# Hybrid encoder block on eight cores: x rows issued from GpSimd's queue, the recurrence spread over three more feed-forward groups

### Which function is being tuned?

```python
def reference(x, c, ...):                      # x (16, 4096, 1024) f32
    c_act = silu(c)
    sh1, sc1, g1, sh2, sc2, g2 = split(c_act @ w_ada + b_ada, 6)
    h = x * (1 + sc1) + sh1
    aq, af, ai, ag, bq, bk, bv, bf, gates = split(h @ w_in)
    ya = hgrn2_mixer(aq, af, ai, ag, lower_bounds, hgrn_norm_w)   # gated linear recurrence, 4 heads of 128
    yb = forgetting_attention(bq, bk, bv, bf, fox_f_bias)         # causal softmax, 8 heads of 64
    gate_a, gate_b = split(sigmoid(gates), 2)
    merged = gate_a * (ya @ w_branch_a) + gate_b * (yb @ w_branch_b)
    x = layer_norm(ALPHA * x + (1 + g1) * (merged @ w_out), ln1_w, ln1_b)
    h = x * (1 + sc2) + sh2
    ffn = (silu(h @ w_ffn_gate) * (h @ w_ffn_up)) @ w_ffn_down    # hidden width 2816
    x = layer_norm(ALPHA * x + (1 + g2) * ffn, ln2_w, ln2_b)
    return x
```

### What was edited?

The four loads of x rows of each tile are issued by GpSimd and no longer by the sync engine, at the same place of the order. And the 16 items of the recurrence, spread before over the nine remaining projection units and seven feed-forward units, are spread over nine and ten.

```diff
@@ def order(NSEQ, NT)
         if not last:
             n_rest = len(rest)
-            rf = spread(rest + f, recurrence_items(i + 1), 0, n_rest + 7)
+            rf = spread(rest + f, recurrence_items(i + 1), 0, n_rest + 10)
             k = rf.index(f[0])
             L += rf[:k]
             f = rf[k:]
@@ def gpsimd_program(e)
+            elif k == "ldx":
+                i, s4 = a
+                s, t = divmod(i, NT)
+                pool.wait_ge(u.free)
+                e.dma_start(out=xres[:, s4, :], in_=x_d[s, t * 512 + s4 * 128:t * 512 + (s4 + 1) * 128, :]).then_inc(sem(T["x", i, s4]), 16)
             elif k == "out":
@@ def sync_program(e)
-            elif k == "ldx":
-                i, s4 = a
-                s, t = divmod(i, NT)
-                sp.wait_ge(u.free)
-                e.dma_start(out=xres[:, s4, :], in_=x_d[s, t * 512 + s4 * 128:t * 512 + (s4 + 1) * 128, :]).then_inc(sem(T["x", i, s4]), 16)
             elif k == "bcl":
```

### What did one profiled run look like?

How to read it: one execution, slowest core, us unless ns; L and a number is a source line. 1 busy time by engine, 2 the same in 40 slices (tenths; PEclk the granted TensorE clock), 3 DMA queues, 4 the chain that set the end, 5 groups by cost and what they waited for, 6 DMA issues and landing times.

```text
span 4574.0 us, 88867 instructions; the slowest of 8 cores (4546.1 to 4574.0 us)
## 1 busy us (share of the span) xinstructions
PE 4380.9 (96%) x30236; PEld 2083.0 (46%) x30236; DVE 2194.4 (48%) x4002; ACT 2457.0 (54%) x4084; POOL 837.2 (18%) x959
## 2 busy tenths in 40 slices
PE   7798999999999999999999999999999999999987
PEld 3343444444444444444444444444444444444443
DVE  4364644545354453542646454453635436254254
ACT  4344453554656657578424345355465674857831
POOL 1021121302012030130121213030211302113020
PEclk8899999999999999999999999999999999999999
DMA  9989746355373553633646463644636346363253
GB/s 312 297 296 323 244 127 202 133 153 181 125 209 107 156 165 100 205 114 102 217 145 213 138 208 125 199 152 128 214 112 207 116 129 203 103 194 119 94 180 129
DMA packets 212131, 786.29 MB, mean 172 GB/s; under 512 B 24122, under 2 KB 24242, under 8 KB 200436
## 3 DMA queue, kind: packets, MB, share of 16 engines
q1 hardware_dynamic: 201716, 746.72, 51.6%
q0 software_dynamic: 9984, 33.89, 2.0%
HBM read 713.40 MB, written 67.13 MB: 171 GB/s over the span
## 4 chain that ended last, share of the span: by engine, by line
PE 86%; DMA 6%; ACT 2%; issue 2%; DVE 2%; SPq 1%; POOL 0%; DVEq 0%; ACTq 0%; POOLq 0%
PE ps L1201 25%; PE ps L1210 13%; PE ps L1055 13%; PE ps L1113 9%; PE ps L1110 7%; PE ps L1233 7%; PE ps L1220 6%; PE ps L1177 3%; DMA ring<-wts_s 3%; DMA V<-wts 2%; ACT PT L1344 1%; PE ps L1192 1%; DMA wts_s<-ring 1%; SPq L1650 0%; DMA y<-xres 0%
## 5 line engine op out<-in xcount | busy, mean ns | idle before, releaser
L1344 ACT ACTIVATE PT<-ps,nb 128x512 bf16<-128x512 f32 (+3 forms) x2304 | 1314.2, 655 | 443.5 <-PE ps L1220 439.4
L1201 PE MATMUL ps<-h2T,ring 128*128 128x512 bf16 x5632 | 1292.7, 381 | 20.1 <-ACT ring L1260 11.8
L1201 PEld LDWEIGHTS ps<-h2T,ring 128*128 128x128 bf16 x5632 | 525.9, 98 | 605.3 <-issue 40.1
L1210 PE MATMUL ps<-ring,G 128*128 128x512 bf16 x2816 | 648.6, 380 | 3.7 <-ACT ring L1260 3.2
L1524 DVE SCALAR_TENSOR_TENSOR TMP<-TMP,ps 128x512 f32<-128x512 f32 x352 | 242.1, 688 | 754.1 <-ACT TMP L1336 753.9
L1113 PE MATMUL ps<-hT,ring 128*128 128x512 bf16 x2048 | 480.5, 383 | 12.4 <-DVE TMP L1504 6.2
L1609 POOL TENSOR_SCALAR rstd<-mv 128x1 f32<-128x1 f32 x128 | 61.1, 477 | 2208.1 <-DVE mv L1511 2208.1
L1055 PE MATMUL ps<-hT,ring 128*128 128x512 bf16 x2048 | 456.9, 381 | 1.3 <-ACT ring L1260 1.2
L1233 PEld LDWEIGHTS ps<-V,PT 128*128 128x128 bf16 x8448 | 291.7, 97 | 231.5 <-issue 230.2
L1504 DVE TENSOR_TENSOR TMP<-ps,bc 128x512 f32<-128x512 f32 x256 | 174.6, 682 | 460.2 <-PE ps L1210 338.8
L1210 PEld LDWEIGHTS ps<-ring,G 128*128 128x128 bf16 x2816 | 260.6, 98 | 284.3 <-issue 7.8
(11 more groups left out here) (168 smaller groups left out, 4062.0 us busy)
## 6 DMA issues: line engine op xcount, KB each, us to landing
ring<-wts_s SPq DMA_DIRECT2D x960, 512.0 KB, 4.5
KT<-wts SPq DMA_DIRECT2D x32, 1024.0 KB, 20.3
V<-wts SPq DMA_DIRECT2D x32, 1024.0 KB, 20.9
wts_s<-ring SPq DMA_DIRECT2D x64, 512.0 KB, 20.9
xres<-x SPq DMA_DIRECT2D x64, 512.0 KB, 18.5
y<-xres POOLq DMA_DIRECT2D x64, 512.0 KB, 9.9
G<-xT SPq DMA_DIRECT2D x112, 256.0 KB, 9.7
bc<-modrow SPq DMA_DIRECT2D x32, 512.0 KB, 10.1
```

The source lines that it names most:

```text
L1201: last = e.matmul(ps[u.b][:, :], lhsT=w[:, kc, (fc % 2) * 128:(fc % 2 + 1) * 128], rhs=h2T[:, kc, :], start=kc == 0, stop=kc == 7)
L1210: last = e.matmul(ps[u.b][:, :], lhsT=G[:, fc, s4 * 128:(s4 + 1) * 128], rhs=w[:, fc - 4 * g, :], start=fc == 0, stop=fc == 21)
L1344: e.activation(out=PT[:, sl + x, q0:512], in_=ps[b][:, q0:512], func=AF.Exp, bias=nb[:, kt, 2 * hp + x:2 * hp + x + 1]).then_inc(sem(u.e[x ...
```

### What were the times without the change?

| what | before |
|---|---|
| time, median of 3 runs | 4576.22 us (4575.43 to 4581.81) |
| time of the profiled execution | 4575.56 us |
| span of its slowest core (core 6) | 4574.0 us; the eight cores 4546.1 to 4574.0 us |
| mean granted TensorE clock | 0.983 on core 6; 0.986 to 0.990 on the others |
| busy, core 6 | PE 4380.9 us (96%), ACT 2457.0 us (54%), DVE 2194.4 us (48%), POOL 837.2 us (18%) |
| chain that ended last | PE 86%, DMA 6%, ACT 2%, DVE 2%, issue 2% |
| x rows | 64 loads of 512 KB from the sync queue, 18.5 us each from issue to landing (median) |
| y rows | 64 stores of 512 KB from GpSimd, 9.9 us each (median) |

### What was predicted before the run?

TensorE was taken to bound the kernel, with 4380.9 of 4574.0 us in matmuls; 10 + 4 = 14 us off 4576, less 3 us for the slowest core, gave 4565 us, range 4550 to 4581.

### Faster or slower?

Slower: a run takes 1.1% more time than it did.

| | before | changed |
|---|---|---|
| time, median | 4579.02 us (4575.43, 4576.22, 4581.81; a fourth at 5229.1 us) | 4631.68 us (4606.31, 4628.80, 4634.56, 4641.89) |
| ratio | | 1.0109, 95% interval 1.0058 to 1.0161 |
| profiled execution; slowest core | 4575.56 us; core 6, 4574.0 us | 4606.31 us; core 2, 4604.8 us |
| spans of the eight cores | 4546.1 to 4574.0 us | 4576.7 to 4604.8 us |

The change makes the kernel 1.1% slower.

A forecast was written before the change was run, and what follows sets the result against it.

The forecast's parts named there:

- a gain of 14 us less 3: Whole kernel: 10 us from ring-load waits plus 4 us before transposes, less 3 since the slowest core may lack these waits.
- strongest way to the other side: Second aff1 pass before the output step costs TensorE 1.5 us in 15 tiles, ring loads gain nothing: 4598 us; slower 0.12.
- The spread's expected gain: Before the recurrence's output transposes: more matmuls to hide behind take 4 us off TensorE's 13.9 us of waits.
- The GpSimd queue: x loads on GpSimd free the sync queue; about 10 of TensorE's 16.1 us of ring-load waits go, the rest is bandwidth.

### Why was the prediction wrong?

**What set the outcome.** The kernel became 1.1% slower through two costs, each of which shows with the other taken away. The wider spread alone costs 0.51% (17.7 us on the median core), the x loads on GpSimd's queue alone 0.37% (9.9 us on the median core); multiplied, 0.88%, inside the interval of the whole change (0.58 to 1.61%). The forecast was 4565 us (4550 to 4581), a gain of 14 us less 3; measured were 4631.7 us. Its strongest way to the other side named 4598 us by a second `aff1` pass of GpSimd ahead of the recurrence's output step; that never happened (of 64 output steps, 14 have one pass ahead and 50 none, before and after), so that this one way pointed to a slower kernel is luck.

In the two profiles the mean span of the eight cores grew by 31.5 us (4560.3 to 4591.8), and all waits of TensorE by 21.3 us (161.7 to 183.0): the score matmuls' by 16.3, those for ring loads by 10.2, while others fell. A part of the rest is clock. From 480 to 4380 us the cores' granted clock was at the lower level (1.2 GHz) for 10.2 us in the mean before and 23.0 us after; at half the rate that is an estimated 6 us more. The prediction had no term for it. With the wider spread and the attention kept in its place it was 1.2 us.

**The spread: a consequence of the edit was left out of the sum.** The prediction read the edit as moving only the recurrence's steps, further apart. But the feed-forward list with the recurrence in it is handed to `pace`, which places every piece of the attention after a cost model. With another list it chose other places: counted in units that are neither attention nor recurrence, tile 2's attention now ended 98 units after the first feed-forward unit in place of 68, tile 6's 92 in place of 111. PSUM banks are handed out in the order of that list, so a score matmul can be given the bank that a recurrence step or a feed-forward group has just used and must wait until VectorE has emptied it. The timeline of the changed kernel on core 0, VectorE and then PE (start us, us, operation, count, idle before and its releaser), shows one of these waits:

```profile
1408.78 3.64 DVE L1535 TENSOR_TENSOR PT<-PT,Ub 128x128 bf16<-128x128 bf16 x4
1412.34 0.68 DVE L1478 TENSOR_TENSOR TMP<-ps,S 128x512 f32<-128x512 f32 x1
```

```profile
1411.32 0.39 PE L1220 MATMUL ps<-QY,KT 64*128 64x512 bf16 x2
1413.16 0.39 PE L1220 MATMUL ps<-QY,KT 64*128 64x512 bf16 x2 [1.46 <-DVE TMP L1478]
```

VectorE first does four mask products of the attention (L1535, 3.64 us), only then reads the recurrence's bank (L1478), and the second pair of score matmuls stands 1.46 us until that is done. What makes VectorE late is that two of the four products are long. The timeline of the same core, VectorE's two long products and then GpSimd:

```profile
1409.13 0.85 DVE L1535 TENSOR_TENSOR PT<-PT,Ub 128x128 bf16<-128x128 bf16 x1
1409.90 2.38 DVE L1535 TENSOR_TENSOR PT<-PT,Ub 128x128 bf16<-128x128 bf16 x1
```

```profile
1408.79 1.11 POOL L1603 TENSOR_TENSOR FB<-FB,ms 128x512 f32<-128x512 f32 x1 [0.20 <-POOL ms L1599]
1409.86 2.35 POOL L1617 TENSOR_TENSOR xres<-xres,bc 128x1024 f32<-128x1024 f32 x1
```

One product runs beside GpSimd's output step and one beside its `aff1` pass, and ends when that does. Of the 512 mask products of this core, 486 took at most 0.23 us; the other 26 took 0.58 to 2.39 us, and GpSimd was at work during each of them. It was 26 on every core, and before 10 on every core. With them VectorE's busy time grew from 2195.2 to 2220.3 us (core 0). All ten long waits of the score matmuls (1.4 to 1.8 us each on this core) come within 8 us of such a pair, of about 0.9 and 2.4 us. They stand in ten of the 16 tiles and make 16.5 to 17.0 us on a core (whole change), with the 0.3 us that was there before. The prediction had looked at GpSimd's passes only for what they do to GpSimd's own next step.

The control: with the recurrence spread wider but the attention put back where it was, the ratio was 0.9999 (0.9985 to 1.0013), the wait 0.3 us and the long mask products 9 on each core; with the attention moved and the recurrence left alone, the median core took 4550.9 us, before 4556.8 us, the wait was again 0.3 us, and the long products were 4. The long waits take both side by side. The same order with the `aff1` passes elsewhere was not tried, so how much of the wait is GpSimd's doing and how much the order of the banks is not parted.

**The spread's expected gain came, and was worth nothing.** The forecast took 4 us off the waits of 13.9 us in front of the recurrence's output transposes. They fell to 9.3 us, by 4.6, so this term was about right in size. But the same spread leaves, in the second of the four chunks of a tile, only one short unit (`cum`) between the key transpose and its use, and TensorE waits 0.4 us there, 15 times, 6.5 us in all. With the attention kept in place the two sides cancel: the ratio is 0.9999.

**The GpSimd queue: the term had the wrong sign.** The forecast said that the sync queue's 31.2 us of waiting for stores of y make the ring loads (the loads of the weights) late, and that of the 16.1 us that TensorE waits for them 10 us would go. The 31.2 us did go, entirely. TensorE's waits for ring loads did not: after 480 us the mean of the eight cores was 4.3 us before, 9.1 us with the x loads moved alone and 14.4 us with the whole change. The step that failed is the cause of the late loads. The 16.1 us were read on the one core that had the most; in the same profile the sync queue of core 1 stood for 21.5 us and that of core 7 for 29.0 us, with ring waits of 0 and 2.3 us. (Cores 5 and 6, which stood longest, 29.4 and 31.2 us, also waited most, 9.8 and 16.1 us, so a part there is possible; but with the standing gone everywhere the waits grew.) What remains a cause is the DMA engines' time. On one queue an x load stood behind the ring loads issued before it. On a queue of its own it shares the engines with them. The DMA view of core 0 from 504 to 520 us, before and then after (packets, MB, share of the 16 engines):

```profile
q1 hardware_dynamic: 1116, 4.08, 96.6%
q8 instruction: 1, 0.02, 0.4%
q0 software_dynamic: 4, 0.01, 0.1%
```

```profile
q1 hardware_dynamic: 526, 1.92, 57.4%
q8 instruction: 1, 0.02, 0.3%
q0 software_dynamic: 471, 1.69, 40.6%
```

The sync queue (q1), on which the weights come, moved 1.92 MB, and GpSimd's queue (q0) nearly as much, 1.69 MB of x. The 4.08 MB of before are weights, x and two other loads together, since x then came on q1; what changed is less the sum than the order. Before, the ring load issued at 494.7 us landed at 512.8 us, ahead of the first x rows (514.3 us). After, the ring loads issued at 493.8 and 494.3 us landed at 520.7 and 522.4 us, behind three of the four x loads (509.1 to 518.9 us), though those were issued later. Over the ring loads issued between 494 and 530 us (before, then after: count, KB, median us to landing):

```profile
ring<-wts_s SPq DMA_DIRECT2D x10, 512.0 KB, 17.0
```

```profile
ring<-wts_s SPq DMA_DIRECT2D x9, 512.0 KB, 24.6
```

Over the whole run x came sooner (13.5 us in place of 18.5). TensorE stood for a ring load 7.16 us:

```profile
521.09 2.72 PE L1113 MATMUL ps<-hT,ring 128*128 128x512 bf16 x6 [7.16 <-DMA ring<-wts_s]
```

And the wait was not all of it. The six matmuls behind it took 2.72 us; in this stretch the granted clock was 0.50, which is 1.2 GHz, and 0.98 from 524 to 528 us, where 19 matmuls took 3.97 us. (Stretch, length, busy time and count of PE, PEld, DVE, ACT and POOL, granted clock, DMA share, GB/s:)

```profile
521.09:523.81 2.72, 2.71 (x6) 1.06 (x8) 0.00 (x0) 0.00 (x0) 0.00 (x0) 0.50 0.95 348
524.00:528.00 4.00, 3.97 (x19) 1.82 (x19) 0.00 (x0) 1.19 (x2) 0.00 (x0) 0.98 0.86 284
```

The page "DMA: Bandwidth & Descriptors" of the Trainium skill (section "Queues, rings and completion order") says that each DMA engine goes round between the queues for which it has work; the near-equal shares of q0 and q1 above agree. Its section "Rules for kernel authors" says that spreading DMAs over issuing engines gains no bandwidth; here the two queues together moved 3.6 MB in those 16 us, one queue 4.1 MB, which agrees.

That it is the queue and not the moment was tried: with each x load on GpSimd's queue but issued at its old moment, the slowest ring load beside it still took 20.1 us to land (before 18.0) and the median core 4565.6 us. There the evidence is thinner, two executions. Of the 9.9 us that the x loads cost the median core, the longer waits for ring loads make about half (4.8 us in the mean of one profile's cores); the rest is not located. Which cores are hit changes from execution to execution, and the time is that of the slowest: with the whole change the ring waits were 2.1 to 28.5 us, and 22.6 us on the slowest core.

**What stays open.** The whole change was 1.09% slower, its parts give 0.88%; the intervals leave room for that. Whether the two costs also strengthen each other was not tried, nor was a second queue other than GpSimd's. Both kernels that moved only one of attention and recurrence also put the attention ahead of the recurrence step within a gap; what that alone does was not tried.

### What carries over to other kernels?

Before costing an edit to a list that a scheduler reads, print the order that comes out and compare it whole: here a change from 7 to 10 moved the attention by up to 30 units, and its cost lay there. A wait of a DMA queue is worth something only if an engine waits behind it on most cores; look at that wait on all cores before forecasting a gain. Traffic that nobody is waiting for is better left behind the urgent loads on their own queue: here a second queue gave it nearly half of the DMA engines beside them. When a short VectorE instruction turns long, look at what GpSimd does at that moment. And a wait of TensorE of several us can cost more than itself, when the clock is at the lower level behind it.

### What did the runs show of the hardware that was not expected?

Two DMA queues with work shared the 16 DMA engines almost evenly (1.92 and 1.69 MB in 16 us), though one carried urgent weights and the other rows not needed for some time. And the waits that an order of work makes repeat on all eight cores to a tenth of a microsecond (16.7 to 16.8 us), while waits for DMA differ from core to core by the full size of the effect (0.0 to 19.8 us): the spread over the cores tells the two kinds apart in one profile.

A 128x128 bf16 product on VectorE that takes at most 0.23 us (486 of 512) took up to 2.39 us while GpSimd worked on an f32 product of 128x1024 or 128x512 elements; all 26 long ones stood beside GpSimd's work. Others beside it stayed short, so not every overlap costs.
